# Banded-value jobs at the end of the projections, gate chunks on two alternating banks, and the causal mask's quarter zeroed by VectorE

**Trace summary.** How to read it: one execution, slowest core, us unless ns; L and a number is a source line. 1 busy time by engine, 2 the same in 40 slices (tenths; PEclk the granted TensorE clock), 3 DMA queues, 4 the chain that set the end, 5 groups by cost and what they waited for, 6 DMA issues and landing times.

```text
span 4048.2 us, 66818 instructions; the slowest of 8 cores (4012.6 to 4048.2 us)
## 1 busy us (share of the span) xinstructions
PE 3726.4 (92%) x23164; PEld 1925.4 (48%) x23164; DVE 1745.5 (43%) x2982; ACT 2109.9 (52%) x3200; POOL 171.1 (4%) x250
## 2 busy tenths in 40 slices
PE   7768989889998999989999899998999989999898
PEld 3434534454444545445445454454544545455553
DVE  3255433553335533454343543425434255332353
ACT  4253533634457343754448554495544964448833
POOL 0010001000010000100000000000000000000000
PEclk9989999899999999999999999999999999999999
DMA  9846998278961788227761356302463014541043
GB/s 174 146 85 122 166 186 180 63 149 171 216 153 40 184 195 207 81 74 189 214 195 37 98 176 221 136 25 84 150 204 139 17 59 168 183 157 35 25 141 120
DMA packets 106467, 543.09 MB, mean 134 GB/s; under 512 B 10784, under 2 KB 12064, under 8 KB 70048
## 3 DMA queue, kind: packets, MB, share of 16 engines
q1 hardware_dynamic: 79936, 375.00, 27.3%
q0 software_dynamic: 26208, 163.82, 24.4%
HBM read 632.33 MB, written 70.25 MB: 174 GB/s over the span
## 4 chain that ended last, share of the span: by engine, by line
PE 77%; ACT 7%; DMA 6%; DVE 5%; issue 5%; ACTq 0%; DVEq 0%; SPq 0%; POOL 0%; POOLq 0%
PE psall L742 26%; PE psall L762 14%; PE psall L866 7%; PE psall L882 4%; PE psall L910 4%; PE psall L1034 4%; PE psall L1049 3%; DMA wring<-wall 3%; PE psall L1058 2%; PE psall L723 2%; ACT ftmp L1106 2%; PE psall L798 2%; PE psall L839 2%; ACT ftmp L1108 1%; PE psall L801 1%
## 5 line engine op out<-in xcount | busy, mean ns | idle before, releaser
L742 PE MATMUL psall<-hT,wring 128*128 128x512 bf16 x5248 | 1144.2, 380 | 25.4 <-DMA wring<-scr 22.3
L742 PEld LDWEIGHTS psall<-hT,wring 128*128 128x128 bf16 x5248 | 514.5, 98 | 650.1 <-issue 37.2
L762 PE MATMUL psall<-U,wring 128*128 128x512 bf16 (+1 forms) x3344 | 634.0, 347 | 15.7 <-DMA wring<-wall 15.7
L1426 DVE TENSOR_TENSOR ftmp<-ftmp,psall 128x512 f32<-128x512 f32 x352 | 242.3, 688 | 667.9 <-ACT ftmp L1199 667.9
L762 PEld LDWEIGHTS psall<-U,wring 128*128 128x128 bf16 x3344 | 328.1, 98 | 295.4 <-issue 18.7
L1194 ACT ACTIVATE ftmp<-psall 128x512 f32<-128x512 f32 x352 | 209.9, 596 | 470.1 <-PE psall L742 439.1
L1267 ACT ACTIVATE U<-psall 128x1024 bf16<-128x1024 f32 (+3 forms) x322 | 294.2, 972 | 47.6 <-PE psall L882 31.9
L801 PE MATMUL psall<-hT,wring 128*128 128x512 bf16 x1280 | 300.9, 379 | 1.9 <-DVE bkT L1468 1.9
L1440 DVE SCALAR_TENSOR_TENSOR x_sb<-psall,x_sb 128x512 f32<-128x512 f32 (+1 forms) x152 | 92.3, 607 | 485.5 <-PE psall L762 485.5
L1146 ACT ACTIVATE U<-x_sb 128x512 bf16<-128x512 f32 x104 | 65.5, 629 | 436.4 <-DVE x_sb L1440 422.5
L910 PE MATMUL psall<-hT,wring 128*128 128x512 bf16 x768 | 233.4, 406 | 49.8 <-ACT ftmp L1292 48.6
(11 more groups left out here) (146 smaller groups left out, 4201.3 us busy)
## 6 DMA issues: line engine op xcount, KB each, us to landing
wring<-scr SPq DMA_DIRECT2D x159, 1024.0 KB, 6.4
wring<-wall POOLq DMA_DIRECT2D x91, 1024.0 KB, 12.9
wring<-scr SPq DMA_DIRECT2D x78, 704.0 KB, 4.4
wring<-scr SPq DMA_DIRECT2D x57, 768.0 KB, 4.1
wring<-wall POOLq DMA_DIRECT2D x50, 704.0 KB, 8.4
scr<-wring SPq DMA_DIRECT2D x31, 1024.0 KB, 11.6
wring<-wall POOLq DMA_DIRECT2D x39, 768.0 KB, 7.6
x_sb<-xT SPq DMA_DIRECT2D x32, 512.0 KB, 11.6
```

The costliest lines, as they stand in the source:

```text
L742: mm = e.matmul(ps[b][:, :], Wv(i, ((2 * (fc % 2) + part) * 8 + kc) * 128, 128), hT[:, kc, :], start=(kc == 0), stop=(kc == 7))
L762: mm = e.matmul(ps[b][:, cols], Wv(i, fc * 128, 128), hid(fc)[:, cols], start=(fc == 0), stop=(fc == NFC - 1))
L1426: e.tensor_tensor(out=sg, in0=sg, in1=bank_of(kg)[:, :], op=ALU.mult).then_inc(*release(kg))
```

**Timings so far.**

| what | before |
|---|---|
| time, median of 3 runs | 4056.42 us |
| profiled execution: its time, span of the slowest core | 4049.74 us, 4048.2 us |
| spans of the 8 cores | 4012.6 to 4048.2 us |
| busy: PE, ACT, DVE | 3726.4 us (92%), 2109.9 us (52%), 1745.5 us (43%) |
| chain that ended last: PE, ACT, DMA, DVE | 77%, 7%, 6%, 5% |
| mean granted TensorE clock, slowest core | 0.971 |
| L1267, exponential of an A block, 128x1024 (means of two groups) | 972 and 974 ns |
| L801, matmul of a feature-major projection job | 379 ns, pipelined: 8 in 1.73 us to the next start |
| L886, mask matmuls of a diagonal block (256 in all) | two take 0.12 us to the next start |
| L817, rotation matmuls waiting for VectorE's `qn` | 21.2 us in 54 waits |

**Reference program.**

```python
# one layer; rmsnorm, swiglu as usual; 4096 tokens, D_MODEL 1024
x = x + 0.5 * swiglu(rmsnorm(x), wg1, wu1, wd1)
h = rmsnorm(x)
aq, ak, av, bq, bk, bv, cq = split(h @ w_in)
aq, ak = rope(rmsnorm(aq)), rope(rmsnorm(ak))
# A: differential attention, 4 heads, 2 score maps each; a 128-query block sees
# all keys up to its own 64-token chunk
mask = chunk_id[q0:q1, None] >= chunk_id[None, :q1]
p = softmax(where(mask, q.k * scale, NEG));  o_a = rmsnorm((p[0] - lam * p[1]) @ av)
# B: 8 heads, own 64-token chunk and 8 before it, relative bias
o_b = softmax(bq.bk * scale + bias, in band) @ bv
# C: 4 heads over 256 memory tokens
o_c = softmax(cq.mk * scale) @ mv
gates = sigmoid(h @ w_gate + b_gate)
x = x + (sum_n gates[n] * (branch[n] @ w_branch[n])) @ w_out
x = x + 0.5 * swiglu(rmsnorm(x), wg2, wu2, wd2)
out = rmsnorm(x)
```

**Modification.** The four banded-value jobs leave attention A and become the last jobs of the projections, in the banks of that rotation, each read by one VectorE copy. In the projections the rotation matmul of a roped job is issued one step later, ahead of that step's statistics matmul. A transpose in attention B or C now takes the bank that the next gate chunk would have, without advancing the rotation, so that gate chunks alternate strictly. For t > 0 the two matmuls that add the mask to a diagonal block's scores are left out, and VectorE writes zero into the masked quarter (64 keys by 64 queries, both maps) of the exponentials; the value matmuls of such a block wait for that.

```diff
--- before.py
+++ after.py
@@ -324,18 +324,17 @@
     kept = None
 
     def take(self):
-        b = super().take()
-        return super().take() if b == self.kept else b
+        return self.banks[self.n % 2]
 
     def keep(self):
-        self.kept = self.take()
+        self.kept = super().take()
         return self.kept
 
 
 JOBS = [("av", i) for i in range(4)]
-JOBS += [(nm, i) for nm in ("ak", "aq", "bk", "bq", "cq") for i in range(4)]
+JOBS += [(nm, i) for nm in ("ak", "aq", "bk", "bq", "cq", "bv") for i in range(4)]
 ROPED = ("ak", "aq")
-TOKEN_MAJOR = ("av",)
+TOKEN_MAJOR = ("av", "bv")
 FM = [i for i, (nm, _) in enumerate(JOBS) if nm not in TOKEN_MAJOR]
 RP = [i for i, (nm, _) in enumerate(JOBS) if nm in ROPED]
 JOB = {j: i for i, j in enumerate(JOBS)}
@@ -576,11 +575,6 @@
     sig, dsig, at = V.sig, V.dsig, V.at
     vacant, beside, filled, full, release, released = V.vacant, V.beside, V.filled, V.full, V.release, V.released
     NORM_GAIN = (PV_FFN1, PV_MIX, PV_FFN2, PV_FIN)
-
-    def bv_plan(t, j):
-
-        over = min(9, 4 * t + 3)
-        return 8 * (j + 1) // over - 8 * j // over if j < over else 0
 
     def b_blocks(t):
         return list(range(max(0, 4 * t - 4), 4 * t + 4))
@@ -804,17 +798,17 @@
                     unit_end[i] = key
                 if step == 0 and t > 0:
                     stat_group(t, 1, 7, 1)
+                if step - 3 in RP:
+                    key = ("rt", t, step - 3)
+                    q.wait_ge(*vacant(key, b := nb.take()))
+                    q.wait_ge(*released(("pj", t, step - 3)))
+                    e.matmul(ps[b][:, :], C(CM_ROT), qn[:, RP.index(step - 3) % 2, :],
+                             start=True, stop=True).then_inc(*filled(key))
                 if step - 1 in FM:
                     key = ("hs", t, step - 1)
                     q.wait_ge(*vacant(key, b := nb.take()))
                     q.wait_ge(*at("hsq", t, step - 1))
                     e.matmul(ps[b][:, :], C(JOB_CM[JOBS[step - 1][0]]), sqh[:, FM.index(step - 1) % 2, :],
-                             start=True, stop=True).then_inc(*filled(key))
-                if step - 2 in RP:
-                    key = ("rt", t, step - 2)
-                    q.wait_ge(*vacant(key, b := nb.take()))
-                    q.wait_ge(*released(("pj", t, step - 2)))
-                    e.matmul(ps[b][:, :], C(CM_ROT), qn[:, RP.index(step - 2) % 2, :],
                              start=True, stop=True).then_inc(*filled(key))
 
         def a_tail(t, h, nb):
@@ -829,22 +823,7 @@
             mm.then_inc(*filled(key))
             yield
 
-        def banded_values(t):
-
-            i = unit("in_bv")
-            for ci in range(4):
-                key = ("bv", t, ci)
-                q.wait_ge(*vacant(key, 3))
-                for kc in range(8):
-                    mm = e.matmul(ps[3][:, :], hT[:, kc, ci * 128:(ci + 1) * 128], Wv(i, kc * 512, 512),
-                                  start=(kc == 0), stop=(kc == 7))
-                    if kc == 7:
-                        mm.then_inc(*filled(key))
-                        unit_end[i] = key
-                    yield
-
         def attention_a(t, tails, nb, side):
-            beside_scores = banded_values(t)
             nkb = 4 * t + 4
             order = [(h, j) for h in range(4) for j in range(nkb)]
             q.wait_ge(*at("vones"))
@@ -859,7 +838,7 @@
                 if j >= 4 * t:
                     q.wait_ge(*released(("pj", t, JOB["av", j - 4 * t])))
                 E = a_exp(n)
-                q.wait_ge(*released(("aS", t, h, j)))
+                q.wait_ge(*(at("azero", t, h, j) if t > 0 and j >= 4 * t else released(("aS", t, h, j))))
                 for comp in range(2):
                     for qb in range(qb0, 4):
                         g = 4 * comp + qb
@@ -880,14 +859,12 @@
                 for comp in range(2):
                     rows = slice(comp * 64, comp * 64 + 64)
                     mm = e.matmul(ps[b + comp][:, c0:T], akT[rows, h, j * 128:(j + 1) * 128], aqT(h)[rows, c0:T],
-                                  start=True, stop=not diag, skip_group_check=True)
-                if diag:
+                                  start=True, stop=not (diag and t == 0), skip_group_check=True)
+                if diag and t == 0:
                     for comp in range(2):
                         mm = e.matmul(ps[b + comp][:, c0:c0 + 128], C(CM_IDENT), C(CM_MASKA), start=False,
                                       stop=True, skip_group_check=True)
                 mm.then_inc(*filled(key))
-                for _ in range(bv_plan(t, j)):
-                    next(beside_scores)
                 for w in plan[n]:
                     weighted(w)
                 tick(tails)
@@ -942,7 +919,7 @@
                 if j == order[0][1]:
                     q.wait_ge(*vacant(("bO", t, cc), bo))
                     q.wait_ge(*beside(("bO", t, cc), bo + 1))
-                q.wait_ge(*released(("bv", t, 3)))
+                q.wait_ge(*released(("pj", t, JOB["bv", 3])))
                 q.wait_ge(*at("bE", t, cc, j))
                 for half in range(2):
                     for qb in range(qlo, qhi + 1):
@@ -1230,7 +1207,7 @@
                     if nm == "av":
                         e.copy(out=job_dst(t, nm, ci),
                                in_=bank_of(key)[:, :].rearrange("p (a c) -> p a c", c=128)).then_inc(*release(key))
-                    else:
+                    elif step in FM:
                         m = FM.index(step)
                         if m >= 2:
                             q.wait_ge(*full(("hs", t, FM[m - 2])))
@@ -1453,6 +1430,11 @@
 
         def projections(t):
             for step in range(len(JOBS) + 2):
+                if 1 <= step <= len(JOBS) and JOBS[step - 1][0] == "bv":
+                    key = ("pj", t, step - 1)
+                    q.wait_ge(*full(key))
+                    e.tensor_copy(out=job_dst(t, *JOBS[step - 1]),
+                                  in_=bank_of(key)[:, :].rearrange("p (a c) -> p a c", c=64)).then_inc(*release(key))
                 if step - 1 in FM:
                     nm, ci = JOBS[step - 1]
                     m = FM.index(step - 1)
@@ -1529,11 +1511,10 @@
         def attention_a(t, tails):
             for h in range(4):
                 for j in range(4 * t + 4):
-                    if j + 1 == min(9, 4 * t + 3):
-                        key = ("bv", t, h)
-                        q.wait_ge(*full(key))
-                        e.tensor_copy(out=job_dst(t, "bv", h),
-                                      in_=bank_of(key)[:, :].rearrange("p (a c) -> p a c", c=64)).then_inc(*release(key))
+                    if t > 0 and j >= 4 * t:
+                        c0 = (j - 4 * t) * 128
+                        q.wait_ge(*released(("aS", t, h, j)))
+                        e.memset(a_exp(h * (4 * t + 4) + j)[64:128, :, c0:c0 + 64], 0.0).then_inc(*sig("azero", t, h, j))
                     tick(tails)
                 while tails:
                     tick(tails)
```

**Predicted.** TensorE was taken to bound the kernel, busy 92% of the span. Terms: 50 (start) + 45 (gates) - 9 (values moved, net) + 13 (mask) - 8 (zeroing waits) + 4 (rotations) = 95 us, so 3961 us, range 3920 to 4008.

**After the run.** Run time stayed within half a per cent, down by 0.44%.

The changed kernel is faster by 0.44%: the ratio to the kernel before is 0.9956, with a 95% interval of 0.9937 to 0.9975. On 4056.42 us that is 18 us (4056.42 x 0.0044), where 95 us had been forecast. It took 4036.87 and 4040.29 us; three more of its runs, like others further down, showed the cores of one die at a lower clock and are left out of every comparison.

What follows compares the result with a forecast made beforehand.

Steps and rivals of the forecast that it cites:

- the later rotation: Projections: rotation matmuls issued one step later give perhaps 4 us of the 21 us waited there.
- the gates: Gate chunks after branch transposes: strict bank alternation removes most of 48.6 us of tanh waits and clock dips; 45 us counted.
- the moved jobs: Value jobs at the end of the projections: 32 times 0.216 us, a cost of 6.9 us a tile.
- the banded values: Attention A: blocks without a value matmul run faster, giving back 32 times 0.18 us, 5.8 us a tile.
- the clock at its start: Start of attention A: granted clock falls to 0.53 for 7.3 us after the wait, costing about 3.4 us more.
- Start of attention A: First scores wait 3.18 us for the last query job's bank; other banks last gain 6.5 us a tile, about 50 us.
- Mask: Diagonal blocks: 224 mask matmuls go, gaining 13 us; new waits for VectorE's zeroing take back about 8 us.
- The feared wait for VectorE: Diagonal blocks: late zeroing, TensorE waits over 1 us at each of 112, clock falls; about 4090 us; chance of slower 0.03.

**Why the prediction was wrong.**

The direction was right, the size was not: 3961 us was forecast, within 3920 to 4008, and the change brought 18 us, not 95. By stage, attention A gave 44 us less than forecast, the later rotation 25 and the gates about 20, and the moved jobs cost some 7 less.

**The main cause: attention A did not give the banded values back.** The forecast took TensorE's pace with such a matmul in the block (1.10 us) and without (0.91 to 0.92 us) and multiplied the 0.18 us by all 32 matmuls of a tile, 5.8 us, or 1.44 us for each head. In tiles 3 to 7 three of the four heads gave back nothing. At a head's start only scores run, at ScalarE's pace of 0.91 us, and there four of a head's eight banded-value matmuls had stood in gaps and cost nothing. Taken out, they left idle times of 0.40 to 0.53 us, and the granted clock fell to 0.50 for 3.4 us in 70 of 120 heads (heads 2 to 4 of tiles 3 to 7, all cores; none of them before). Heads without such a stretch were 0.90 us shorter than before, heads with one 0.62 us longer, and the mean over all was -0.02 us. So of the 1.44 us some 0.5 were never there, and the clock took the other 0.9 (1.52 us in 70 of 120 heads). With the values back in attention A and the zeroing kept, none of 120 heads had a stretch; with the values moved and nothing zeroed, 63 had. The clock that came back in the first head was lost again in the others: half-clock time in attention A was 75.8 us before and 73.5 after (eight tiles, mean of the cores). Together with the first head (3.6 us shorter in tiles 3 to 7, the start's clock and the values in one) attention A fell by 33.8 us over all tiles, where the forecast's terms for it add up to 78: 27 for the clock at its start, 46 for the values (8 x 5.8), 5 for the mask.

The Trainium skill, in "TensorE: Matmul & The Clock Gate", section "A second HAM failure mode: psum-queue depth-cycling", describes a kernel whose short pauses between groups of matmuls make the clock swing between its two levels while the matmul at the upper level keeps its 379 ns. This trace agrees: ahead of the 70 stretches no single pause was over 0.53 us, and the projections' matmuls took 379 ns in the median.

**The later rotation cost 21 us; it had been counted as 4 us gained.** The forecast expected one more step of delay to return a part of the 21 us that rotation matmuls waited for VectorE. That wait did go, but the statistics matmuls then waited 30.7 us, against 5.0 before. With the rotation alone put back, the projections fell from 501.7 to 480.3 us and the kernel came to 0.9908 of the kernel before. The timeline of the changed kernel shows what the delay did (start, length, engine):

```profile
3629.07 0.10 PEld L805 LDWEIGHTS psall<-qn,cm 128*128 128x128 bf16 x1
3629.19 0.74 DVE L1450 SCALAR_TENSOR_TENSOR qn<-psall,pv,ftmp 128x512 bf16<-128x512 f32 x1
...
3630.15 0.10 PEld L811 LDWEIGHTS psall<-sqh,cm 128*128 128x128 bf16 x1 [0.99 <-issue]
...
3630.71 0.69 ACT L1083 ACTIVATE ftmp<-psall,sm 128x512 f32<-128x512 f32 x1 [0.57 <-PE psall L811]
...
3631.49 0.63 ACT L1085 ACTIVATE ftmp<-ftmp 128x512 f32<-128x512 f32 x1
...
3632.23 0.75 DVE L1450 SCALAR_TENSOR_TENSOR qn<-psall,pv,ftmp 128x512 bf16<-128x512 f32 x1 [0.44 <-ACT ftmp L1085]
...
3633.20 0.10 PEld L811 LDWEIGHTS psall<-sqh,cm 128*128 128x128 bf16 x1 [1.19 <-issue]
```

A roped step takes three of the eight banks in turn. With the rotation ahead of it, the statistics matmul (L811) takes the third, which is the bank of the job two steps earlier, and that is free only after VectorE's multiply (L1450). Each statistics matmul starts 0.22 us after such a multiply ends (3629.93, 3632.98), the multiply needs the logarithm and exponential of the statistics before it, and the round takes 3.04 us (3629.19 to 3632.23). In the old order the rotation took that bank, which needs that multiply's result anyway, and VectorE went round in 2.5 to 2.6 us, its own work. The profile names ScalarE as the releaser of L811, but the square that ends there belongs to a later job, by the order of the code. That the 21 us come from the rotation's place is measured; that it is the bank, and not the order in itself, is read from the code and the timeline and was not run by itself.

**Gates: 45 us forecast, 23 to 26 us measured.** The mechanism was right: the gate chunks' 48.6 us of waits for ScalarE went, and with the strict alternation alone in the kernel before attention B and C fell by 23.3 us. The forecast let all but a little of the wait turn into time and added clock that would return. But 12.8 us came back as waits for VectorE's copy of the transposed output, and the half-clock time in attention B did not fall (81.9 us before, 84.8 after, over eight tiles, mean of the cores).

**Start of attention A: 50 us forecast.** The wait of 25.5 us went: another order of the projections' banks, alone in the kernel before, takes 23.8 us out of the projections. The clock came back in the first head too, with value jobs at the end of the projections. With that bank order alone part of it came back (2.8 us at half clock in such a head, 6.2 before), but TensorE idled 1.3 us more there, and attention A stayed at 629.1 us. The first head's 3.6 us in tiles 3 to 7 hold this gain and that of its values; the runs don't part them.

**Mask: 13 us gained and 8 us lost forecast, 2 to 6 us measured.** With the mask matmuls back, attention A took 597.5 us, against 595.3. Like heads without half clock differ by 0.22 us (-0.68 against -0.90 to before), which over the 28 heads of tiles 1 to 7 would be 6 us (an estimate); how often the clock fell (64 and 70 of 120 heads) blurs the rest. The feared wait for VectorE hardly exists: value matmuls waited for the zeroing 1.8 us in four places, as a zeroing takes 165 ns and VectorE mostly waits for ScalarE there. Of the 0.48 us that the four diagonal blocks of a head save on TensorE (4 x 0.12) no more than half became time; that ScalarE's pace kept the rest is likely, not shown.

**The cost of the moved jobs was about right.** 6.9 us a tile were forecast, 55 us; moved alone they lengthened the projections by 22.9 us while the wait of 25.5 us went, so they cost about 48 us. Part of the difference may be the wait of the last statistics matmul for its square (5.0 us in all before), which the jobs now fill; that was not measured by itself.

**What to carry to other kernels.**

Before moving work off an engine that looks busy, see block by block whether it stands in gaps that another engine's pace leaves: a mean pace hid here that 4 of 8 pieces were free. Work in such gaps also kept TensorE's clock up here, so price the gap that opens, and not only the work that leaves. And when issue order changes in a bank rotation, work out anew which tenant each take waits for: here a step put off to spare waits of 0.4 us went with a loop through three engines, and 21 us.

**What the runs showed of the hardware.**

Pauses of 0.40, 0.52 and 0.53 us between score pairs, with TensorE busy 2.45 of 3.9 us, were followed by 3.4 us at half clock (0.50). The same kernel drew such a stretch in 70 of 120 like heads and not in the others, though the pauses at the head's start were the same in both kinds, to 0.01 us. With one matmul more in each gap, in the kernel before, the pauses were 0.16 to 0.31 us, and no such head had a stretch. So the pauses alone do not say whether the clock will fall in a given head; what decides it, no run here shows. Heads came in two kinds, on average 1.5 us apart (-0.90 and +0.62 us). That is as much as the whole 1.44 us that a head had been forecast to gain, and it made attention A's return from the change a matter of how often the clock fell.
